# Two squared-ReLU MLPs of a two-block transformer kernel: up blocks alternated with down blocks of four output by four inner tiles

## The chip, the cores and the metric

The kernel runs on one core of a Trainium2 chip. The metric is the device time of the whole program in microseconds (us). TensorE is written PE, its weight loads PEld, VectorE DVE, ScalarE ACT, GpSimd POOL and SyncE SP, as in the profile.

## The reference: what is computed

Two transformer stages follow each other on 512 tokens of width 1024 in float32. The second stage puts 16 meta tokens ahead and has two layers; each layer ends with the MLP that this change is about:

```python
def _sqrelu_mlp(h, w_up, w_down):
    a = jax.nn.relu(jnp.einsum('bld,df->blf', h, w_up))
    return jnp.einsum('blf,fd->bld', a * a, w_down)
...
    for i in range(DEPTH_2):
        h = _rmsnorm(hres, norm_g[i, 0])
        ...
        hres = hres + _rmsnorm(m, norm_g[i, 1])
        h = _rmsnorm(hres, norm_g[i, 2])
        hres = hres + _rmsnorm(_sqrelu_mlp(h, w_up[i], w_down[i]), norm_g[i, 3])
```

The hidden width is 4096, so `w_up` is 1024 by 4096 and `w_down` 4096 by 1024.

## The kernel before

**Tiles.** Activations lie transposed: 128 features on the partitions, tokens along the free axis. The width 1024 is KD = 8 tiles, the hidden width 4096 is FF2 = 32 tiles. The first of the two MLPs (called MLP2 in names: `B_MLP2`, `P_MLP2`, and l = 0) runs on 514 tokens, each tile in two matmuls of 256 and 258 columns; the second (MLP3, l = 1) on 512 tokens, one matmul of 512 columns. Each float32 product is made of three fp32r matmuls: high weight by high input, high by low, low by high (L314 to L316 in `project`).

**The weight stream.** All weights come as one stream of blocks of 1 MB, 16 tiles of 128 by 128 each. For block b, SP starts the load into slot b % 2 of `w_raw`. ACT copies it to `w_hi` (L285, `act_hi` and `act_next`), once PE has finished block b - 2 (semaphore `ps_full`). DVE subtracts to make `w_lo` (L296, `dve_lo`), which counts `wlo`, and PE starts block b when `wlo` is at least b + 1. Each MLP is 32 blocks.

**A block.** An up block makes two hidden tiles out of eight inner tiles; a down block makes two output tiles out of eight hidden tiles of a chunk. Each takes one pair of PSUM tiles; pairs alternate between two slots, of two tiles each (`banks(slot, o)`). `pair_of(b)` is the number of the first pair of block b. PE counts `ps_full` when a tile is complete, DVE counts `ps_free` when it has read one.

**A chunk.** An MLP is NCH2 = 4 chunks, each of four up blocks and then four down blocks. After an up block DVE takes the two tiles out of PSUM with ReLU and the norm's factor (L1640). ACT squares them (L1041) and copies them to the high part (L1045), and DVE subtracts to make the low part (L1645), which counts `hid_lo`. After a down block DVE adds its two tiles to the accumulator `acc` in SBUF (L1657). POOL has set `acc` to zero ahead of each MLP (`zero_acc`, L674). The last block of a chunk is done tile after tile (`by_tile`), the others alternate between their two tiles.

**Order.** Every engine runs its own program in the order in which it is written; semaphores tie the engines together. ACT's program has, for each up block, the cast of the next weight block, then the squares and copies of this one. So has DVE's: `dve_lo` of the next block, then the two reads from PSUM, then the two low parts. After each MLP comes `act_post`, `dve_post` and `pe_post_stat`: squares of `acc`, their sum over features (POOL adds the first seven, PE sums over partitions), the root, and the addition to `h`.

Of the kernel before, what the change touches and what calls it, by code (L numbers as in the profile page):

```python
# [8 lines left out]
P = 128  # L9
D = 1024  # L10
KD = D // P
S = 512
META = 16
# [26 lines left out]
NBLK = B_MLP3 + 8 * NCH2  # L40
MANY = {B_UQ: 4, B_UKV: 4, B_PLEP: 4, B_OUT2: 4}
EARLY = 6
# [24 lines left out]
def build(nc, wstream, xT, metaT, pT, pos, small, lam, out):  # L67
# [3 lines left out]
    with ctx:  # L71
# [39 lines left out]
        def tt(k, n=T, rows=P):  # L111
            return tmp[0:rows, k * T:k * T + n]
# [178 lines left out]
        def act_next(act, i):  # L291
            act_hi(act, i % 2, i // 2 + 1, used(i - 2) if i >= 2 else None)
# [339 lines left out]
        def _(pool):  # L632
# [60 lines left out]
            zero_acc(2)  # L693
# [4 lines left out]
            zero_acc(4)  # L698
# [4 lines left out]
        def _(act):  # L703
# [323 lines left out]
            def act_mlp(l, b0, p0, si, ntok):  # L1027
                def chunk(c, pi=None):
                    head = isinstance(c, int) and c == 0
                    for j in range(KD // 2):  # L1030
                        if head and j == 0:
                            act_next(act, b0 + 2)
                            act_root(act, si, p0 % 2, ntok, T - ntok)
                        elif not (head and j == 1):
                            act_hi(act, (b0 + j + 1) % 2, (b0 + j + 1) // 2 + 1 + 4 * c, 2 * (p0 + j) + 16 * c)
                        for o in range(2):
                            n = FF2 * l + 2 * j + o + 8 * c
                            act.wait_ge(ps_free, 2 * (p0 + j) + o + 1 + 16 * c)
                            if not (head and n < 2):
                                act.wait_ge(s("hid_lo"), n - 1)  # L1040
                            act.activation(tt(2 + o, ntok), tt(o, ntok), ACT.Square).then_inc(s("hid_a"), 1)  # L1041
                        for o in range(2):
                            n = FF2 * l + 2 * j + o + 8 * c
                            act.wait_ge(s("hid_a"), n + 1)
                            act.activation(a_hid(0, 2 * j + o)[:, 0:ntok], tt(2 + o, ntok), ACT.Copy).then_inc(s("hid_hi"), 1)  # L1045
                    for j in range(4, 8):
                        if not (pi == 5 and j == 7):
                            act_hi(act, (b0 + j + 1) % 2, (b0 + j + 1) // 2 + 1 + 4 * c, 2 * (p0 + j) + 16 * c)
                        if pi is not None and j > 4:
                            post_squares(act, pi, j - 5, p0 + 4 + 8 * c, ntok, T - ntok)  # L1050
                return chunk
            mlp = act_mlp(0, B_MLP2, P_MLP2, 6, NLATE)
            mlp(0)
            with act.Fori(1, NCH2 - 1) as c:
                mlp(c)
            mlp(NCH2 - 1, 3)
            act_post(act, 3, P_CONV - 4, NLATE, LATE, nxt_c0=LATE, between=lambda: act_next(act, B_CONV + 1))
# [22 lines left out]
            mlp = act_mlp(1, B_MLP3, P_MLP3, 10, S)  # L1080
            mlp(0)
            with act.Fori(1, NCH2 - 1) as c:
                mlp(c)
            mlp(NCH2 - 1, 5)
            act_post(act, 5, P_MLP3 + 8 * NCH2 - 4, S, META)
# [3 lines left out]
        def _(dve):  # L1089
# [534 lines left out]
            def dve_mlp(l, b0, p0, si, ntok):  # L1624
                r = rr[:, 0, T - ntok:T]

                def chunk(c, last=False):
                    head = isinstance(c, int) and c == 0
                    for j in range(KD // 2):
                        if head and j == 0:  # L1630
                            dve_lo(dve, b0 + 2, b0 % 2)
                        elif not (head and j == 1):
                            dve_lo(dve, b0 + j + 1 + 8 * c, (b0 + j + 1) % 2)
                        if head and j == 0:
                            dve_rstd(dve, si, ntok, T - ntok)
                            dve.wait_ge(rstd, si + 1)
                        for o in range(2):
                            n = 2 * (p0 + j) + o + 1 + 16 * c
                            dve.wait_ge(ps_full, n)
                            dve.scalar_tensor_tensor(tt(o, ntok), banks((p0 + j) % 2, o, ntok), 0.0,  # L1640
                                                     r, op0=ALU.max, op1=ALU.mult).then_inc(ps_free, 1)
                        for o in range(2):
                            n = FF2 * l + 2 * j + o + 8 * c
                            dve.wait_ge(s("hid_hi"), n + 1)
                            dve.tensor_tensor(a_hid(1, 2 * j + o)[:, 0:ntok], tt(2 + o, ntok),  # L1645
                                              a_hid(0, 2 * j + o)[:, 0:ntok].bitcast(f32), ALU.subtract).then_inc(s("hid_lo"), 1)
                    if head:
                        dve.wait_ge(acc_zero, 2 + l)
                    for j in range(4, 8):
                        if not (last and j == 7):  # L1650
                            dve_lo(dve, b0 + j + 1 + 8 * c, (b0 + j + 1) % 2)
                        for o in range(2):
                            n = 2 * (p0 + j) + o + 16 * c
                            dve.wait_ge(ps_full, n + 1)
                            dve.wait_ge(ps_free, n)
                            dst = ac(2 * (j - 4) + o)[:, T - ntok:T]
                            dve.tensor_tensor(dst, dst, banks((p0 + j) % 2, o, ntok), ALU.add).then_inc(ps_free, 1)  # L1657
                return chunk
            mlp = dve_mlp(0, B_MLP2, P_MLP2, 6, NLATE)
            mlp(0)  # L1660
            with dve.Fori(1, NCH2) as c:
                mlp(c)
# [36 lines left out]
            mlp = dve_mlp(1, B_MLP3, P_MLP3, 10, S)  # L1699
            mlp(0)  # L1700
            with dve.Fori(1, NCH2 - 1) as c:
                mlp(c)
            mlp(NCH2 - 1, last=True)
# [4 lines left out]
        def _(pe):  # L1708
# [494 lines left out]
            def pe_mlp(l, b0, p0, zi, si, ntok):  # L2203
                def chunk(c):
                    head = isinstance(c, int) and c == 0
                    for j in range(8):
                        pe.wait_ge(wlo, b0 + j + 1 + 8 * c)
                        if j < 4:
                            ready = z_ready_for(pe, zi) if head and j == 0 else None
                        else:  # L2210
                            ready = (lambda k: pe.wait_ge(s("hid_lo"), FF2 * l + k + 1 + 8 * c)) if j == 4 else None
                        project(pe, (b0 + j) % 2, (p0 + j) % 2, 0, KD, z_part if j < 4 else hid_part, ntok,
                                2 * (p0 + j - 1) + 16 * c, ready, j == 7,
                                (lambda: pe_stat(pe, si, p0 % 2, ntok, T - ntok)) if head and j == 1 else None)
                return chunk
            mlp = pe_mlp(0, B_MLP2, P_MLP2, 4, 6, NLATE)
            mlp(0)
            with pe.Fori(1, NCH2) as c:
                mlp(c)
# [11 lines left out]
            mlp = pe_mlp(1, B_MLP3, P_MLP3, 6, 10, S)  # L2231
            mlp(0)
            with pe.Fori(1, NCH2) as c:
                mlp(c)
# [4 lines left out]
def pack_weights(w_in, w_uq, w_ukv, w_out, w_gate, w_up, w_down, w_ple_proj, w_ple_gate, w_in_2, w_out_2, w_up_2, w_down_2):  # L2239
# [56 lines left out]
    def mlp(up, down):  # L2296
        for c in range(NCH2):
            columns(up[:, c * D:(c + 1) * D])
            columns(down[c * D:(c + 1) * D])
# [64 lines left out]
```

## Time and profile before

| | |
|---|---|
| time, median of 3 runs | 2021.13 us (2018.09 to 2021.14) |
| profiled execution, first to last instruction | 2017.0 us |
| PE busy | 1934.1 us, 96% of the span |
| DVE busy | 1052.6 us, 52% |
| ACT busy | 680.2 us, 34% |
| POOL busy | 171.3 us, 8% |
| PE's mean granted clock | 0.984 of full speed |
| first MLP of this change | 1067 to 1430 us of the span |
| second MLP of this change | 1647 to 1998 us |

The profiled execution has no total of its own beside its span. The span runs from the first instruction to the last, and is 4.1 us below the median of the timed runs, so this much lies around it. The two MLPs take 714 us, a little over a third of the span.

### The profile page before, as it was taken

The page shows a single profiled execution, that of the slowest core. Times are in us where ns is not written, and L with a number is a line of the kernel's source. Part 1 is how long each engine was busy: PE and PEld are TensorE (multiplying, and loading weights), DVE is VectorE, ACT ScalarE, POOL GpSimd, SP SyncE. Part 2 cuts the span into 40 slices and gives each one's busy share as a digit, 9 for nine tenths or more (in the row PEclk, how much of TensorE's full clock was granted, in tenths as well). Part 3 has the DMA queues.
Part 4 walks back from the last instruction along what each step waited for, and adds up shares of the span by engine and source line. Part 5 has one row for each costly group of instructions (what it writes and reads, how often), then busy time and mean ns, then how long its engine had stood idle before and what let it go on. Part 6 is the DMA issues. An engine that isn't in the chain of part 4 may idle for free.

```text
span 2017.0 us, 27467 instructions
## 1 busy us (share of the span) xinstructions
PE 1934.1 (96%) x11390; PEld 1685.0 (84%) x11390; DVE 1052.6 (52%) x1482; ACT 680.2 (34%) x960; POOL 171.3 (8%) x129
## 2 busy tenths in 40 slices
PE   7999889999999999999989999999899989999996
PEld 6876777888888788989889999999899868888885
DVE  7677646434434776666655343434655464343343
ACT  4555433212223344443434132223322243223131
POOL 3000033000000220000022000001300130000002
PEclk9999989999999999999999999999899999999998
DMA  5120121322222221111121222222222212222221
GB/s 178 70 98 22 53 84 63 105 84 105 98 90 104 81 87 63 43 43 48 59 84 63 93 96 84 104 83 87 72 92 84 105 63 91 97 98 90 102 85 42
DMA packets 26050, 166.05 MB, mean 82 GB/s; under 512 B 3808, under 2 KB 4064, under 8 KB 6624
## 3 DMA queue, kind: packets, MB, share of 16 engines
q1 hardware_dynamic: 25232, 163.52, 22.8%
q8 instruction: 72, 1.18, 0.2%
q10 hardware_dynamic: 720, 1.14, 0.2%
q14 instruction: 26, 0.21, 0.0%
HBM read 162.55 MB, written 2.10 MB: 82 GB/s over the span
## 4 chain that ended last, share of the span: by engine, by line
PE 85%; DVE 10%; ACT 2%; issue 2%; DMA 0%; POOL 0%; SPq 0%; ACTq 0%; DVEq 0%; POOLq 0%
PE ps L314 23%; PE ps L315 23%; PE ps L316 23%; PE ps L1997 2%; DVE ps L471 2%; PE ps L1998 2%; PE ps L1999 2%; DVE h L484 2%; PE ps L2051 1%; DVE z_lo L422 1%; DVE w_lo L296 1%; PE ps L1711 1%; PE ps L2105 1%; PE ps L1713 1%; PE ps L1712 1%
## 5 line engine op out<-in xcount | busy, mean ns | idle before, releaser
L314 PE MATMUL ps<-z_hi,w_hi 128*128 128x256 f32 (+1 forms) x1632 | 567.0, 347 | 32.7 <-DVE z_lo L422 29.7
L315 PE MATMUL ps<-z_lo,w_hi 128*128 128x256 f32 (+1 forms) x1632 | 562.9, 345 | 0.0
L316 PE MATMUL ps<-z_hi,w_lo 128*128 128x256 f32 (+1 forms) x1632 | 562.0, 344 | 0.0
L296 DVE TENSOR_TENSOR w_lo<-w_raw,w_hi 128x2048 fp32r<-128x2048 f32 x151 | 346.1, 2292 | 162.6 <-ACT w_hi L285 162.5
L285 ACT ACTIVATE w_hi<-w_raw 128x2048 fp32r<-128x2048 f32 x151 | 287.8, 1906 | 395.8 <-PE ps L316 382.9
L314 PE MATMUL ps<-arena,w_hi 128*128 128x512 f32 (+1 forms) x1140 | 390.1, 342 | 3.5 <-issue 1.9
L315 PE MATMUL ps<-arena,w_hi 128*128 128x512 f32 (+1 forms) x1140 | 390.3, 342 | 0.0
L316 PE MATMUL ps<-arena,w_lo 128*128 128x512 f32 (+1 forms) x1140 | 389.6, 342 | 0.0
L314 PEld LDWEIGHTS ps<-z_hi,w_hi 128*128 128x128 f32 x1632 | 312.7, 192 | 79.4 <-issue 24.0
L316 PEld LDWEIGHTS ps<-z_hi,w_lo 128*128 128x128 f32 x1632 | 312.4, 191 | 38.7
L315 PEld LDWEIGHTS ps<-z_lo,w_hi 128*128 128x128 f32 x1632 | 313.0, 192 | 37.3 <-issue 0.7
L314 PEld LDWEIGHTS ps<-arena,w_hi 128*128 128x128 f32 x1140 | 216.1, 190 | 32.8 <-issue 4.0
L316 PEld LDWEIGHTS ps<-arena,w_lo 128*128 128x128 f32 x1140 | 216.3, 190 | 26.2
L315 PEld LDWEIGHTS ps<-arena,w_hi 128*128 128x128 f32 x1140 | 216.3, 190 | 25.5
L1657 DVE TENSOR_TENSOR acc<-acc,ps 128x514 f32<-128x514 f32 (+1 forms) x64 | 44.1, 689 | 190.6 <-PE ps L316 188.1
L402 POOL COPY ssum<-sq 128x512 f32<-128x512 f32 (+2 forms) x12 | 16.5, 1372 | 1419.2 <-ACT sq L394 1192.5
L405 POOL TENSOR_TENSOR ssum<-ssum,sq 128x512 f32<-128x512 f32 (+2 forms) x78 | 121.7, 1561 | 128.5 <-ACT sq L394 124.5
L1997 PE MATMUL ps<-z_hi,w_hi 128*128 128x264 f32 x384 | 116.7, 304 | 3.4 <-DVE acc L1492 1.8
L1041 ACT ACTIVATE tmp<-tmp 128x514 f32<-128x514 f32 (+1 forms) x64 | 40.5, 634 | 228.8 <-DVE tmp L1640 226.8
L1640 DVE SCALAR_TENSOR_TENSOR tmp<-ps,rr 128x514 f32<-128x514 f32 (+1 forms) x64 | 44.1, 692 | 128.3 <-PE ps L316 127.8
L1998 PE MATMUL ps<-z_lo,w_hi 128*128 128x264 f32 x384 | 109.3, 285 | 0.0
L1999 PE MATMUL ps<-z_hi,w_lo 128*128 128x264 f32 x384 | 108.8, 283 | 0.0
(299 smaller groups left out, 2040.3 us busy)
## 6 DMA issues: line engine op xcount, KB each, us to landing
w_raw<-wstream SPq DMA_DIRECT2D x151, 1024.0 KB, 4.8
out<-h SPq DMA_DIRECT2D x8, 256.0 KB, 2.0
w_raw<-wstream SPq DMA_DIRECT2D x2, 512.0 KB, 6.7
h<-xT ACTq DMA_DIRECT2D x4, 256.0 KB, 7.2
h<-xT SPq DMA_DIRECT2D x4, 256.0 KB, 6.7
rope_cs<-pT SPq DMA_DIRECT2D x1, 512.0 KB, 5.5
acc<-pos SPq DMA_DIRECT2D x1, 256.0 KB, 10.9
acc<-lam SPq DMA_DIRECT2D x1, 128.0 KB, 10.3
```

Source lines behind the costliest of these rows:

```text
L285: act.activation(w_hi[:, slot, :], w_raw[:, slot, :], ACT.Copy).then_inc(whi, 1)
L296: dve.tensor_tensor(w_lo[:, slot, :], w_raw[:, slot, :], w_hi[:, slot, :].bitcast(f32), ALU.subtract).then_inc(wlo, 1)
L314: pe.matmul(dst, wh, zh, start=(k == 0), stop=False)
L315: pe.matmul(dst, wh, zl, start=False, stop=False)
L316: last = pe.matmul(dst, wl, zh, start=False, stop=(k == nk - 1))
L405: pool.tensor_tensor(ssum[:, c0:c0 + ntok], ssum[:, c0:c0 + ntok], sq[:, k % 2, c0:c0 + ntok], ALU.add).then_inc(summed, 1)
L1041: act.activation(tt(2 + o, ntok), tt(o, ntok), ACT.Square).then_inc(s("hid_a"), 1)
L1640: dve.scalar_tensor_tensor(tt(o, ntok), banks((p0 + j) % 2, o, ntok), 0.0, r, op0=ALU.max, op1=ALU.mult).then_inc(ps_free, 1)
L1657: dve.tensor_tensor(dst, dst, banks((p0 + j) % 2, o, ntok), ALU.add).then_inc(ps_free, 1)
L1997: pe.matmul(dst, wh, zh, start=(k == 0), stop=False)
L1998: pe.matmul(dst, wh, zl, start=False, stop=False)
L1999: last = pe.matmul(dst, wl, zh, start=False, stop=(k == KD - 1))
```

## The change

The stream of weights of the two MLPs is put in another order, and the code that consumes it with it. An MLP is still 16 up blocks (`UPS`) and 16 down blocks. The order is now up 0, up 1, then up i and down i - 2 in turn for i = 2 to 15, then down 14 and down 15 (`up_block`, `down_block`). A down block now makes four output tiles (half of the width) out of four hidden tiles, in place of two out of eight; it is done tile after tile, and takes two pairs of PSUM tiles (`MANY`). Each output tile is thus brought to `acc` eight times in place of four; the first two down blocks copy, the others add, and POOL's two memsets of `acc` are gone. The hardware loops over chunks (`Fori`) are gone too; all 32 blocks are written out. Here is the core, without ACT's and DVE's parts that the rows below show in order:

```diff
+UPS = FF2 // 2
+def up_block(i):
+    return i if i < 2 else 2 * i - 2
+def down_block(q):
+    return 2 * q + 3 if q < UPS - 2 else q + UPS
 MANY = {B_UQ: 4, B_UKV: 4, B_PLEP: 4, B_OUT2: 4}
+MANY.update({b + down_block(q): 2 for b in (B_MLP2, B_MLP3) for q in range(UPS)})
...
-            zero_acc(2)
...
-            zero_acc(4)
...
+                for i in range(2, UPS):
+                    act_next(act, b0 + up_block(i) + 1)
+                    act_next(act, b0 + up_block(i) + 2)
+                    square_and_split(i)
+                act_next(act, b0 + 2 * UPS - 1)
+                p_out = pair_of(b0 + 2 * UPS - 2)
+                post_squares(act, pi, 0, p_out, ntok, T - ntok)
+                post_squares(act, pi, 1, p_out, ntok, T - ntok)
+                if pi != 5:
+                    act_next(act, b0 + 2 * UPS)
+                post_squares(act, pi, 2, p_out, ntok, T - ntok)
...
+                def down(q):
+                    b = b0 + down_block(q)
+                    for t in range(4):
+                        n = 2 * pair_of(b) + t
+                        dve.wait_ge(ps_full, n + 1)
+                        dst, src = ac(4 * (q % 2) + t)[:, T - ntok:T], banks((pair_of(b) + t // 2) % 2, t % 2, ntok)
+                        if q < 2:
+                            dve.tensor_copy(dst, src).then_inc(ps_free, 1)
+                        else:
                             dve.wait_ge(ps_free, n)
+                            dve.tensor_tensor(dst, dst, src, ALU.add).then_inc(ps_free, 1)
...
+                for i in range(2, UPS):
+                    b = b0 + up_block(i)
+                    dve_lo(dve, b + 1, (b + 1) % 2)
+                    up(i)
+                    dve_lo(dve, b + 2, b % 2)
+                    down(i - 2)
+                dve_lo(dve, b0 + 2 * UPS - 1, (b0 + 1) % 2)
+                down(UPS - 2)
+                if l == 0:
+                    dve_lo(dve, b0 + 2 * UPS, b0 % 2)
+                down(UPS - 1)
...
+                def down(q):
+                    b, c = b0 + down_block(q), q // 2
+                    p = pair_of(b)
+                    pe.wait_ge(wlo, b + 1)
+                    pe.wait_ge(s("hid_lo"), FF2 * l + 4 * c + 4)
+                    for t in range(4):
+                        pe.wait_ge(ps_free, 2 * p + t - 1 if t > 1 else 2 * pair_of(b - 1))
+                        for k in range(4):
+                            at = (4 * t + k) * P
+                            wh, wl = w_hi[:, b % 2, at:at + P], w_lo[:, b % 2, at:at + P]
+                            for a, e in cuts_of(ntok):
+                                dst = banks((p + t // 2) % 2, t % 2, ntok)[:, a:e]
+                                zh, zl = (a_hid(x, 4 * (c % 2) + k)[:, a:e] for x in range(2))
+                                pe.matmul(dst, wh, zh, start=(k == 0), stop=False)
+                                pe.matmul(dst, wh, zl, start=False, stop=False)
+                                last = pe.matmul(dst, wl, zh, start=False, stop=(k == 3))
+                        last.then_inc(ps_full, 1)
```

ACT's program, first MLP, before: the end of the up blocks of the first chunk. L285 is the cast of a weight block, L1041 the squares, L1045 the copies to the high part.

```order
490 L285 ACTIVATE w_hi<-w_raw 128x2048 [waits ps_full,raw_in1]
491 L1041 ACTIVATE tmp<-tmp 128x514 [waits hid_lo,ps_free] x2
492 L1045 ACTIVATE arena<-tmp 128x514 [waits hid_a] x2
493 L285 ACTIVATE w_hi<-w_raw 128x2048 [waits ps_full,raw_in0]
494 L1041 ACTIVATE tmp<-tmp 128x514 [waits hid_lo,ps_free] x2
495 L1045 ACTIVATE arena<-tmp 128x514 [waits hid_a] x2
```

The same place in the changed kernel, where L299 is the cast, L1046 the squares and L1049 the copies (lines of the changed kernel).

```order
490 L299 ACTIVATE w_hi<-w_raw 128x2048 [waits ps_full,raw_in1]
491 L299 ACTIVATE w_hi<-w_raw 128x2048 [waits ps_full,raw_in0]
492 L1046 ACTIVATE tmp<-tmp 128x514 [waits hid_lo,ps_free] x2
493 L1049 ACTIVATE arena<-tmp 128x514 [waits hid_a] x2
494 L299 ACTIVATE w_hi<-w_raw 128x2048 [waits ps_full,raw_in1]
495 L299 ACTIVATE w_hi<-w_raw 128x2048 [waits ps_full,raw_in0]
496 L1046 ACTIVATE tmp<-tmp 128x514 [waits hid_lo,ps_free] x2
```

Two casts now stand ahead of each up block's squares. The second of them is of the block two after the up block, so it waits for the end of that up block itself.

DVE's program, first MLP, before: the last up block and the first down blocks of the first chunk. L296 is a block's low part, L1640 reads hidden tiles from PSUM, L1645 makes their low parts, L1657 adds to `acc`.

```order
968 L296 TENSOR_TENSOR w_lo<-w_raw,w_hi 128x2048 [waits whi]
969 L1640 SCALAR_TENSOR_TENSOR tmp<-ps,rr 128x514 [waits ps_full] x2
970 L1645 TENSOR_TENSOR arena<-tmp,arena 128x514 [waits hid_hi] x2
971 L296 TENSOR_TENSOR w_lo<-w_raw,w_hi 128x2048 [waits whi,acc_zero]
972 L1657 TENSOR_TENSOR acc<-acc,ps 128x514 [waits ps_free,ps_full] x2
973 L296 TENSOR_TENSOR w_lo<-w_raw,w_hi 128x2048 [waits whi]
974 L1657 TENSOR_TENSOR acc<-acc,ps 128x514 [waits ps_free,ps_full] x2
```

One turn of up i and down i - 2 in the changed kernel (L310 is the low part of a block, L1636 reads hidden tiles, L1640 makes low parts, L1653 adds to `acc`).

```order
980 L310 TENSOR_TENSOR w_lo<-w_raw,w_hi 128x2048 [waits whi]
981 L1636 SCALAR_TENSOR_TENSOR tmp<-ps,rr 128x514 [waits ps_full] x2
982 L1640 TENSOR_TENSOR arena<-tmp,arena 128x514 [waits hid_hi] x2
983 L310 TENSOR_TENSOR w_lo<-w_raw,w_hi 128x2048 [waits whi]
984 L1653 TENSOR_TENSOR acc<-acc,ps 128x514 [waits ps_free,ps_full] x4
```

A down block has four reads of PSUM in place of two, and all four stand behind the low parts of the hidden tiles and behind the low part of the next weight block.

## Rows read from the trace of the kernel before

**Rows 1.** The page: span, and busy time of each engine.

```profile
span 2017.0 us, 27467 instructions
PE 1934.1 (96%) x11390; PEld 1685.0 (84%) x11390; DVE 1052.6 (52%) x1482; ACT 680.2 (34%) x960; POOL 171.3 (8%) x129
```

**Rows 2.** The chain that ended last, by engine.

```profile
PE 85%; DVE 10%; ACT 2%; issue 2%; DMA 0%; POOL 0%; SPq 0%; ACTq 0%; DVEq 0%; POOLq 0%
```

**Rows 3.** Windows over the MLPs: length, PE, PEld, DVE, ACT, POOL busy, clock, DMA.

```profile
1067.00:1430.00 363.00, 361.97 (x3020) 361.58 (x3020) 141.03 (x131) 101.75 (x111) 19.37 (x10) 1.00 0.25 90
1647.00:1998.40 351.40, 350.04 (x1511) 283.27 (x1511) 138.16 (x130) 99.35 (x106) 17.77 (x10) 1.00 0.24 84
```

**Rows 4.** Timeline of ACT in the first MLP: start, us, instruction, idle before.

```profile
1187.20 1.35 ACT L1041 ACTIVATE tmp<-tmp 128x514 f32<-128x514 f32 x2 [7.29 <-DVE tmp L1640]
...
1210.15 1.92 ACT L285 ACTIVATE w_hi<-w_raw 128x2048 fp32r<-128x2048 f32 x1 [7.27 <-PE ps L316]
1221.63 1.92 ACT L285 ACTIVATE w_hi<-w_raw 128x2048 fp32r<-128x2048 f32 x1 [9.56 <-PE ps L316]
1233.11 1.92 ACT L285 ACTIVATE w_hi<-w_raw 128x2048 fp32r<-128x2048 f32 x1 [9.56 <-PE ps L316]
1244.63 1.92 ACT L285 ACTIVATE w_hi<-w_raw 128x2048 fp32r<-128x2048 f32 x1 [9.60 <-PE ps L316]
1256.21 1.27 ACT L1041 ACTIVATE tmp<-tmp 128x514 f32<-128x514 f32 x2 [9.66 <-DVE tmp L1640]
1257.38 1.14 ACT L1045 ACTIVATE arena<-tmp 128x514 fp32r<-128x514 f32 x2
```

**Rows 5.** Timeline of DVE in the first MLP.

```profile
1189.11 1.30 DVE L1645 TENSOR_TENSOR arena<-tmp,arena 128x514 fp32r<-128x514 f32 x2 [1.22 <-ACT arena L1045]
1191.44 2.29 DVE L296 TENSOR_TENSOR w_lo<-w_raw,w_hi 128x2048 fp32r<-128x2048 f32 x1 [1.03 <-ACT w_hi L285]
...
1209.44 1.49 DVE L1657 TENSOR_TENSOR acc<-acc,ps 128x514 f32<-128x514 f32 x2 [4.23 <-PE ps L316]
...
1238.87 0.69 DVE L1657 TENSOR_TENSOR acc<-acc,ps 128x514 f32<-128x514 f32 x1 [1.51 <-PE ps L316]
...
1258.03 1.30 DVE L1645 TENSOR_TENSOR arena<-tmp,arena 128x514 fp32r<-128x514 f32 x2 [1.22 <-ACT arena L1045]
```

**Rows 6.** Timeline of PE where one up block ends and the next begins.

```profile
1186.87 0.29 PE L316 MATMUL ps<-z_hi,w_lo 128*128 128x258 f32 x1
1186.99 0.28 PE L314 MATMUL ps<-z_hi,w_hi 128*128 128x256 f32 x1
```

**Rows 7.** Timeline of ACT at the end of the first MLP.

```profile
1416.93 1.92 ACT L285 ACTIVATE w_hi<-w_raw 128x2048 fp32r<-128x2048 f32 x1 [8.52 <-PE ps L316]
1418.75 1.14 ACT L394 ACTIVATE sq<-acc 128x514 f32<-128x514 f32 x2
```

**Rows 8.** Timeline of ACT in the second MLP, down blocks.

```profile
1785.50 1.92 ACT L285 ACTIVATE w_hi<-w_raw 128x2048 fp32r<-128x2048 f32 x1 [6.93 <-PE ps L316]
1796.63 1.92 ACT L285 ACTIVATE w_hi<-w_raw 128x2048 fp32r<-128x2048 f32 x1 [9.22 <-PE ps L316]
```

**Rows 9.** Timeline of PE, a start after a short wait, at full clock.

```profile
1640.79 0.50 PE L314 MATMUL ps<-z_hi,w_hi 128*128 128x512 f32 x1 [0.47 <-DVE z_lo L422]
1641.12 0.39 PE L315 MATMUL ps<-z_lo,w_hi 128*128 128x512 f32 x1
1641.36 0.40 PE L316 MATMUL ps<-z_hi,w_lo 128*128 128x512 f32 x1
```

**Rows 10.** Timeline of PE: its idle times of 1.8 to 3 us at full clock.

```profile
36.84 0.79 PE L314 MATMUL ps<-z_hi,w_hi 128*128 128x512 f32 x1 [2.90 <-DVE w_lo L296]
191.53 0.50 PE L1711 MATMUL ps<-w_hi,arena 128*128 128x512 f32 x1 [1.86 <-DVE arena L1284]
687.60 0.47 PE L314 MATMUL ps<-arena,w_hi 128*128 128x512 f32 x1 [1.93 <-issue]
751.92 0.36 PE L1997 MATMUL ps<-z_hi,w_hi 128*128 128x264 f32 x1 [1.83 <-DVE acc L1492]
```

**Rows 11.** Windows around them: length, five engines busy, granted clock, DMA.

```profile
36.00:41.00 5.00, 4.16 (x11) 3.32 (x12) 3.78 (x5) 2.43 (x2) 0.00 (x0) 0.66 0.57 206
188.00:193.00 5.00, 3.13 (x14) 2.10 (x12) 3.82 (x7) 3.63 (x7) 0.00 (x0) 1.00 0.00 0
685.00:693.00 8.00, 6.07 (x20) 4.56 (x20) 7.93 (x13) 1.84 (x3) 0.00 (x0) 0.79 0.01 2
749.00:755.00 6.00, 4.17 (x34) 3.99 (x34) 4.68 (x6) 1.26 (x2) 0.00 (x0) 1.00 0.00 0
```

**Rows 12.** Timeline of POOL in the first MLP: the memset, and the last sum.

```profile
1070.55 3.62 POOL L674 MEMSET acc<- 128x4224 f32 x1
...
1424.07 1.30 POOL L405 TENSOR_TENSOR ssum<-ssum,sq 128x514 f32<-128x514 f32 x1 [0.31 <-ACT sq L394]
```

More of the change, by code:

```diff
@@ L1025, in _ @@
             act_post(act, 2, P_OUT2 + 3, NLATE, LATE, nxt_c0=LATE, between=lambda: act_next(act, B_MLP2 + 1))
[L1027 to L1057, printed above, removed]
+            def act_mlp(l, b0, p0, si, ntok, pi):
+                def square_and_split(i):
+                    for o in range(2):
+                        n = FF2 * l + 2 * i + o
+                        act.wait_ge(ps_free, 2 * pair_of(b0 + up_block(i)) + o + 1)
+                        if 2 * i + o >= 2:
+                            act.wait_ge(s("hid_lo"), n - 1)
+                        act.activation(tt(2 + o, ntok), tt(o, ntok), ACT.Square).then_inc(s("hid_a"), 1)
+                    for o in range(2):
+                        act.wait_ge(s("hid_a"), FF2 * l + 2 * i + o + 1)
+                        act.activation(a_hid(0, (2 * i + o) % 8)[:, 0:ntok], tt(2 + o, ntok), ACT.Copy).then_inc(s("hid_hi"), 1)
+                act_next(act, b0 + 2)
+                act_root(act, si, p0 % 2, ntok, T - ntok)
+                square_and_split(0)
+                square_and_split(1)
+                for i in range(2, UPS):
[9 more added lines that the diff above has]
+                post_squares(act, pi, 2, p_out, ntok, T - ntok)
@@ L1059, in _ @@
+            act_mlp(0, B_MLP2, P_MLP2, 6, NLATE, 3)
+            act_post(act, 3, pair_of(B_CONV) - 4, NLATE, LATE, nxt_c0=LATE, between=lambda: act_next(act, B_CONV + 1))
             for m in range(4):
@@ L1658, in dve_mlp, with up @@
[L1658 to L1662, printed above, removed]
+                def up(i):
+                    b = b0 + up_block(i)
+                    for o in range(2):
+                        dve.wait_ge(ps_full, 2 * pair_of(b) + o + 1)
+                        dve.scalar_tensor_tensor(tt(o, ntok), banks(pair_of(b) % 2, o, ntok), 0.0, r, op0=ALU.max, op1=ALU.mult).then_inc(ps_free, 1)
+                    for o in range(2):
+                        n, k = FF2 * l + 2 * i + o, (2 * i + o) % 8
+                        dve.wait_ge(s("hid_hi"), n + 1)
+                        dve.tensor_tensor(a_hid(1, k)[:, 0:ntok], tt(2 + o, ntok), a_hid(0, k)[:, 0:ntok].bitcast(f32),
+                                          ALU.subtract).then_inc(s("hid_lo"), 1)
@@ L1698, in _ @@
             dve_post(dve, 4, S, META, nxt_c0=META, early=lambda: dve_lo(dve, B_MLP3 + 1, (B_MLP3 + 1) % 2))
[L1699 to L1703, printed above, removed]
+            dve_mlp(1, B_MLP3, P_MLP3, 10, S)
             dve_post(dve, 5, S, META)
@@ L2203, in pe_mlp @@
             def pe_mlp(l, b0, p0, zi, si, ntok):
[L2204 to L2214, printed above, removed]
@@ L2220, in _ @@
+                up(0, z_ready=z_ready_for(pe, zi))
+                up(1, middle=lambda: pe_stat(pe, si, p0 % 2, ntok, T - ntok))
+                for i in range(2, UPS):
+                    up(i)
+                    down(i - 2)
+                down(UPS - 2)
+                down(UPS - 1)
+            pe_mlp(0, B_MLP2, P_MLP2, 4, 6, NLATE)
             pe_post_stat(pe, 3, NLATE, LATE)
@@ L2296, in mlp, with up_tiles, down_tiles @@
     def mlp(up, down):
-        for c in range(NCH2):
-            columns(up[:, c * D:(c + 1) * D])
-            columns(down[c * D:(c + 1) * D])
+        def up_tiles(i):
+            block(col(up, 2 * i * P), col(up, (2 * i + 1) * P))
+        def down_tiles(q):
+            c, half = divmod(q, 2)
+            rows = down[4 * c * P:(4 * c + 4) * P]
+            block(*[col(rows, (4 * half + t) * P) for t in range(4)])
+        up_tiles(0)
+        up_tiles(1)
+        for i in range(2, UPS):
+            up_tiles(i)
+            down_tiles(i - 2)
+        down_tiles(UPS - 2)
+        down_tiles(UPS - 1)
     mlp(w_up_2[0], w_down_2[0])
```

59 lines of the change are left out of this document (14 added, 45 removed).

## Prediction

> **What bounds the kernel now.** I read the page first, then the chain that ended last, then windows over the two MLPs, and then the timelines of ACT, DVE and PE around the end of an up block. The page says that PE is busy in 96% of the span [rows 1], and the chain goes through PE in 85% [rows 2]. In the two MLPs it is more than that. In the stretch of the first, 363.0 us, PE is busy for 361.97 us, in that of the second, 351.4 us, for 350.04 us, both at a granted clock of 1.00, while DVE works for 141 and 138 us and ACT for about 100 [rows 3]. So PE has 2.4 us of idle time in 714 us, and the reader should see two things. Nothing that removes waits here can bring more than these 2.4 us. And whatever makes PE wait is added in full to the time, since nothing later in the program can hide it.
>
> **What stays.** The bytes of weights, the number of matmuls and their shapes are the same. The new down block works tile after tile. The nearest row for that is the last block of a chunk: the casts at 1233.11 and 1244.63 start at the two ends of one such block, 11.52 us apart, against 11.48 us for the blocks ahead [rows 4]. All 32 down blocks are now of this kind, where 8 were: at most 24 x 0.04 = 1 us, which I leave out of the sum. POOL's two memsets go. The first, 3.62 us, lies beside full PE work [rows 12, 3]: nothing. The loop instructions go too, and their cost is inside the 2.4 us. DVE gets 64 more accumulations of 0.69 us [rows 5], 44 us in all; DVE is at 40% in these stretches, so as work they are hidden. What matters is where they stand in DVE's order.
>
> **The new wait, in the first MLP.** Ahead of its third tile (t = 2) a down block waits until `ps_free` is 2p + 1. This is reached only when DVE has added the block's own tile 0 to `acc`. Let E be the moment at which the up block before it is complete, as ACT and DVE see it. These steps stand ahead of that addition:
> - ACT starts the cast of the block after the down block at E, since it waits for that up block. In the order of before the squares came first, and the cast after them. The cast lasts 1.92 us, and the next instruction starts 1.82 us after it [rows 7].
> - Two squares: the copies start 1.17 us after the first of them [rows 4].
> - DVE's low parts start 0.65 us after the copies (1258.03 against 1257.38) and take 1.30 us [rows 4, 5].
> - Only then DVE turns to the low part of the weight block, whose cast has long been done: 2.29 us. Then the addition of tile 0, 0.69 us [rows 5].
>
> The sum is 1.82 + 1.17 + 0.65 + 1.30 + 2.29 + 0.69 = 7.92 us, with two hand-overs of 0.03 us 7.98, and PE can resume 0.05 us later, at E + 8.03. When would PE want to start tile 2? A block takes 11.48 us [rows 4]. The next block's first matmul starts at 1186.99, and ACT's square at 1187.20 shows the end of the block before, so a block begins at E - 0.21 [rows 4, 6]. Two tiles later is E - 0.21 + 5.74 = E + 5.53. The wait is 2.50 us. A start after a wait costs a little more: 0.33 us to the second matmul where 0.24 is usual [rows 9], so 0.1 us. That is 2.6 us for each down block. The wait ahead of tile 3 is met in time: tile 1 is added at E + 8.7, tile 3 starts at E + 11. So is the next up block's need for its weights, whose low part is ready at E + 7.3.
>
> This happens in the turns i = 2 to 15, 14 times: 14 x 2.6 = 36.4 us. The stall delays no link of the next turn, so it comes back each time at the same size.
>
> **In the second MLP** a block takes 11.13 us [rows 8] and the other steps are as long, within 0.03 us. PE wants tile 2 at E - 0.2 + 5.57 = E + 5.37, and gets it at E + 8.02: 2.65 us, with the start 2.75, times 14 = 38.5 us.
>
> **The two down blocks at the end.** Down 14 has no up block before it; its tile 0 is added after a cast, a low part and the addition, 1.92 + 2.29 + 0.69 = 4.9 us, ahead of 5.5. Down 15 of the first MLP stands on DVE behind the low part of the block that follows the MLP, whose cast ACT starts after the squares of `acc` tiles 0 to 3: 0.69 + 0.63 + 1.9 + 2.29 + 0.69 = 6.2 us after down 14, against 5.5. That is 0.8 us with the start. The tail after the last matmul stays: the last tile's addition, square and column sum. POOL's sum of tile 6 starts some 1.4 us ahead of the end of the last block and took 1.30 us there [rows 12]. Sum of the waits: 36.4 + 38.5 + 0.8 = 75.7 us.
>
> **What the waits do to the clock.** In the trace PE had four idle times between 1.8 and 3 us while its clock was full [rows 10]. After those of 1.83 and 1.86 us the granted clock stayed at 1.00, the 2.4 GHz level. After those of 1.93 and 2.90 us it fell to the 1.2 GHz level for a while: mean clock 0.66 over 5 us and 0.79 over 8 us, both of which are (1 - clock) x length = 1.7 us of matmul time lost [rows 11]. The new waits of 2.5 and 2.65 us lie between the two that fell. But these are two cases, and the two that did not fall are only 0.07 us shorter, so length alone may not decide. From nothing (0 us) to every time (28 x 1.7 = 47.6 us) all is open; I take three in four, 21 x 1.7 = 35.7 us, as the nearer rows fell. The Trainium skill has a case like it, in "TensorE: Matmul & The Clock Gate", section "A second HAM failure mode: psum-queue depth-cycling": a kernel that idles shortly between groups of matmuls as it cycles through PSUM oscillates between the two clocks and loses throughput by it. By that rule the waits cost more than their own length, and the sum would be 2145 with every wait followed by it, where the waits alone give 2097; no stretch of this trace shows it in a regular cadence.
>
> The span of the profiled execution is 2017.0 us and should become 2017.0 + 75.7 + 35.7 = 2128.4; with the 4.1 us around it the median 2021.1 becomes 2132.5.
>
> **Rivals.**
> 1. The waits come and the clock never falls: 2021.1 + 75.7 = 2097. The two idle times of 1.83 and 1.86 us speak for it, the other two against. 12%.
> 2. Every wait is followed by the slow clock: 2021.1 + 75.7 + 47.6 = 2144. 14%. A little more (to 2150) if ACT or DVE are slower beside each other than in the rows.
> 3. The wait isn't on the path: DVE adds tile 0 before E + 5.5. For that 2.5 us of the 8 must be missing, for example if the low parts did not wait for the cast and the squares. DVE's and ACT's orders speak against it. Then the kernel gives 2021 with an uncertainty of some 2 us: the alternation itself changes nothing, since PE was full. 5%.
> 4. Faster. Down blocks tile after tile could run closer to the array's rate: 96 matmuls in 11.48 us are 0.120 us each, while 257 columns at 2.4 GHz are 0.107 us. If the 12 matmuls in a row on one tile did away with this, 16 blocks would gain 16 x 1.2 = 20 us in the first MLP, and about 14 us in the second (48 in 11.13 us, 0.232 us against 0.213). It decides only if the waits are absent too, or shorter than 1.2 us; then 1987 at best. The chunk's last block, 11.52 against 11.48 us, speaks against it. 3%.
> 5. The wait is there but smaller than worked out, by some part of the chain that overlaps, so 1 to 2 us each, with or without the clock: 2050 to 2090. 6%.
>
> The forecast, waits of 2.6 to 2.75 us with the slow clock after some but not all, has 60%.
>
> **How the numbers follow.** The predicted time is that of the forecast, 2132 us. With rivals 1 and 2 its cases run from 2097 to 2144; with a few us for the steps' own spread the range is 2092 to 2150, which leaves out rivals 3 to 5. A change within 0.2%, 4 us, can't be told from none here. Slower by more than that: the forecast and rivals 1, 2 and 5, 92%. Within it: rival 3, 5%. Faster: 3%.
>
> **What would show it.** In the profile after, PE should have 28 idle times of 2.5 to 2.7 us, released by DVE's addition to `acc` (its copy in the first two down blocks), each in the middle of a down block, one turn of about 25.6 us apart or 1.7 more. ACT's cast should start at the end of each up block and the squares 1.8 us later. The first MLP should take 38 us more in waits, the second 39. The mean granted clock in both, 1.00 now, should be about 0.95; 1.00 means rival 1. I am wrong at the first step if PE's idle time in the MLPs stays below 10 us, and at the clock if the matmuls behind the waits keep their spacing of 0.12 and 0.23 us. DVE's busy time should rise by about 44 us.

## The result and the profile after

The changed kernel takes 2112.81 us (median of 4 runs, 2111.58 to 2114.3), the kernel before 2021.14 us beside it: ratio 1.0454, 95% interval 1.0441 to 1.0467, so 91.7 us slower. The forecast was 2132 us in a range of 2092 to 2150.

The page and the windows over the two MLPs of the changed kernel answer to [rows 1] and [rows 3]. The windows' columns are the same as there.

```profile
span 2112.0 us, 27197 instructions
PE 1971.7 (93%) x11390; PEld 1710.0 (81%) x11390; DVE 1091.8 (52%) x1546; ACT 677.9 (32%) x960; POOL 156.3 (7%) x127
```

```profile
1070.00:1480.00 410.00, 380.68 (x3014) 377.15 (x3014) 160.21 (x163) 99.76 (x108) 11.07 (x9) 0.96 0.23 80
1702.00:2093.30 391.30, 360.31 (x1500) 286.52 (x1498) 155.88 (x159) 96.91 (x104) 8.35 (x7) 0.97 0.22 76
```

Before, PE had 2.4 us of idle time in the two MLPs together. Now it has 29.3 and 31.0 us, and the clock, which was 1.00, is 0.96 and 0.97. The number of matmuls is the same. DVE works 39 us more, where 44 were forecast: the 64 further reads of PSUM do take 0.69 us each, but records that overlap count once as busy time, and in this order the low parts and the first addition of each turn overlap by 0.09 and 0.08 us (rows below), an estimated 28 x 0.17 = 4.8 us. So the time is lost in two ways, idle PE and a slower PE. The chain of waits in the changed kernel says who ends PE's idle time (waiting engine, what it waited for, us in total, times, longest):

```profile
PE ps L2226 <- DVE acc L1653: 50.8, 25, 2.2
...
PE ps L2226 <- DVE acc L1650: 8.4, 4, 2.2
```

L2226 is the line of a down tile's first matmul, L1653 the addition to `acc`, and L1650 the copy of the first two down blocks. These 29 waits, 59.2 us, are the 28 of the forecast and the short one in the last down block of the first MLP.

The timelines show one turn. First DVE's and ACT's instructions of the first MLP in the changed kernel, answering to [rows 4, 5]. ACT's casts at 1229.14 and 1244.44 start at the ends of an up block and of the down block behind it.

```profile
1228.37 1.41 DVE L1636 SCALAR_TENSOR_TENSOR tmp<-ps,rr 128x514 f32<-128x514 f32 x2 [6.47 <-PE ps L330]
1232.66 1.30 DVE L1640 TENSOR_TENSOR arena<-tmp,arena 128x514 fp32r<-128x514 f32 x2 [2.88 <-ACT arena L1049]
1233.87 2.29 DVE L310 TENSOR_TENSOR w_lo<-w_raw,w_hi 128x2048 fp32r<-128x2048 f32 x1
1236.08 1.48 DVE L1653 TENSOR_TENSOR acc<-acc,ps 128x514 f32<-128x514 f32 x2
```

```profile
1203.88 1.91 ACT L299 ACTIVATE w_hi<-w_raw 128x2048 fp32r<-128x2048 f32 x1 [9.56 <-PE ps L330]
1217.66 1.92 ACT L299 ACTIVATE w_hi<-w_raw 128x2048 fp32r<-128x2048 f32 x1 [9.78 <-PE ps L2228]
1229.14 1.91 ACT L299 ACTIVATE w_hi<-w_raw 128x2048 fp32r<-128x2048 f32 x1 [9.56 <-PE ps L330]
...
1230.96 1.14 ACT L1046 ACTIVATE tmp<-tmp 128x514 f32<-128x514 f32 x2
1232.01 1.14 ACT L1049 ACTIVATE arena<-tmp 128x514 fp32r<-128x514 f32 x2
...
1244.44 1.92 ACT L299 ACTIVATE w_hi<-w_raw 128x2048 fp32r<-128x2048 f32 x1 [11.29 <-PE ps L2228]
```

And PE at the third tile of that down block:

```profile
1234.53 0.28 PE L2228 MATMUL ps<-arena,w_lo 128*128 128x258 f32 x1
1236.81 0.39 PE L2226 MATMUL ps<-arena,w_hi 128*128 128x256 f32 x1 [2.01 <-DVE acc L1653]
1237.04 0.28 PE L2227 MATMUL ps<-arena,w_hi 128*128 128x256 f32 x1
...
1238.13 0.41 PE L2228 MATMUL ps<-arena,w_lo 128*128 128x256 f32 x1
1238.35 0.42 PE L2226 MATMUL ps<-arena,w_hi 128*128 128x258 f32 x1
```

The last rows are at the lower clock: the spacing of the matmuls, 0.12 us, has become 0.21. The reader can take the price of a wait and that of a fall of the clock from ACT's rows. The down block from 1203.88 to 1217.66 had a wait and no fall of the clock: 13.78 us, which is 11.48 + 2.30. The one from 1229.14 to 1244.44 had both: 15.30 us, 1.52 us more. An idle time of 2.01 us thus costs 2.30 us. The profile counts idle time from the recorded end of a matmul, 0.28 us behind its start, where the next would have started after 0.12; the start behind the wait costs another 0.11 (0.23 to the second matmul), and a block done tile after tile 0.04: 2.01 + 0.16 + 0.11 + 0.04 = 2.32.

The same in the second MLP of the changed kernel:

```profile
1825.93 1.92 ACT L299 ACTIVATE w_hi<-w_raw 128x2048 fp32r<-128x2048 f32 x1 [9.22 <-PE ps L330]
1841.05 1.92 ACT L299 ACTIVATE w_hi<-w_raw 128x2048 fp32r<-128x2048 f32 x1 [11.12 <-PE ps L2228]
...
1903.19 1.92 ACT L299 ACTIVATE w_hi<-w_raw 128x2048 fp32r<-128x2048 f32 x1 [9.21 <-PE ps L330]
1916.77 1.92 ACT L299 ACTIVATE w_hi<-w_raw 128x2048 fp32r<-128x2048 f32 x1 [9.58 <-PE ps L2228]
```

A down block with the wait alone takes 13.58 us, 2.45 more than the 11.13 of [rows 8]; with a fall of the clock it takes 15.12, another 1.54. Windows of half a microsecond over both MLPs give the number of falls: behind 10 of the 14 waits in the first, and behind 6 of 14 in the second. The sum is 14 x 2.30 + 14 x 2.45 + 0.7 for the first MLP's last down block = 67.2 us of waits, and 10 x 1.52 + 6 x 1.54 = 24.4 us of clock: 91.6 us, against 91.7 measured.

### The profile page after: what moved, and what is told of

Same layout as the page of the kernel before. It is cut to its first block, busy times and chain, and to the rows that moved or that the text cites. A ratio compares the mean times of both kernels' runs of the same rounds, so it can differ in the third digit from the quotient of the medians.

```text
span 2112.0 us, 27197 instructions
## 1 busy us (share of the span) xinstructions
PE 1971.7 (93%) x11390; PEld 1710.0 (81%) x11390; DVE 1091.8 (52%) x1546; ACT 677.9 (32%) x960; POOL 156.3 (7%) x127
## 3 DMA queue, kind: packets, MB, share of 16 engines
q10 hardware_dynamic: 720, 1.14, 0.1%
## 4 chain that ended last, share of the span: by engine, by line
PE 76%; DVE 15%; ACT 5%; issue 4%; ACTq 0%; POOL 0%; DVEq 0%; POOLq 0%
PE ps L328 17%; PE ps L329 17%; PE ps L330 16%; PE ps L2226 4%; DVE w_lo L310 4%; PE ps L2228 4%; PE ps L2227 4%; PE ps L2001 2%; DVE ps L485 2%; PE ps L2002 2%; PE ps L2003 2%; DVE arena L1640 2%; ACT tmp L1046 2%; DVE h L498 1%; PE ps L2055 1%
## 5 line engine op out<-in xcount | busy, mean ns | idle before, releaser
L299 ACT ACTIVATE w_hi<-w_raw 128x2048 fp32r<-128x2048 f32 x151 | 288.2, 1909 | 698.5 <-PE ps L330 390.0
L310 DVE TENSOR_TENSOR w_lo<-w_raw,w_hi 128x2048 fp32r<-128x2048 f32 x151 | 346.0, 2291 | 136.8 <-ACT w_hi L299 136.7
L2226 PE MATMUL ps<-arena,w_hi 128*128 128x256 f32 (+2 forms) x768 | 259.3, 338 | 59.2 <-DVE acc L1653 50.8
L2227 PE MATMUL ps<-arena,w_hi 128*128 128x256 f32 (+2 forms) x768 | 256.6, 334 | 0.0
L2228 PE MATMUL ps<-arena,w_lo 128*128 128x256 f32 (+2 forms) x768 | 256.5, 334 | 0.0
L2226 PEld LDWEIGHTS ps<-arena,w_hi 128*128 128x128 f32 x768 | 155.3, 202 | 80.1 <-DVE acc L1653 58.7
L2228 PEld LDWEIGHTS ps<-arena,w_lo 128*128 128x128 f32 x768 | 155.0, 202 | 11.8
L2227 PEld LDWEIGHTS ps<-arena,w_hi 128*128 128x128 f32 x768 | 155.1, 202 | 11.4
L1653 DVE TENSOR_TENSOR acc<-acc,ps 128x514 f32<-128x514 f32 (+1 forms) x112 | 77.0, 687 | 157.5 <-PE ps L2228 154.5
L328 PE MATMUL ps<-arena,w_hi 128*128 128x512 f32 (+1 forms) x372 | 144.5, 388 | 4.1 <-issue 3.5
L329 PE MATMUL ps<-arena,w_hi 128*128 128x512 f32 (+1 forms) x372 | 144.1, 387 | 0.0
L330 PE MATMUL ps<-arena,w_lo 128*128 128x512 f32 (+1 forms) x372 | 143.3, 385 | 0.0
L1636 DVE SCALAR_TENSOR_TENSOR tmp<-ps,rr 128x514 f32<-128x514 f32 (+1 forms) x64 | 44.2, 693 | 172.8 <-PE ps L330 172.3
L419 POOL TENSOR_TENSOR ssum<-ssum,sq 128x512 f32<-128x512 f32 (+2 forms) x78 | 117.2, 1502 | 114.2 <-ACT sq L408 110.6
```

What stands on the lines that cost most here:

```text
L310: dve.tensor_tensor(w_lo[:, slot, :], w_raw[:, slot, :], w_hi[:, slot, :].bitcast(f32), ALU.subtract).then_inc(wlo, 1)
L328: pe.matmul(dst, wh, zh, start=(k == 0), stop=False)
L329: pe.matmul(dst, wh, zl, start=False, stop=False)
L330: last = pe.matmul(dst, wl, zh, start=False, stop=(k == nk - 1))
L419: pool.tensor_tensor(ssum[:, c0:c0 + ntok], ssum[:, c0:c0 + ntok], sq[:, k % 2, c0:c0 + ntok], ALU.add).then_inc(summed, 1)
L1636: dve.scalar_tensor_tensor(tt(o, ntok), banks(pair_of(b) % 2, o, ntok), 0.0, r, op0=ALU.max, op1=ALU.mult).then_inc(ps_free, 1)
```

## The experiments

**The least wait.** The theory was that the whole loss hangs on PE's wait for DVE's reading of the block's own tiles.

```diff
-                    project(pe, b % 2, pair_of(b) % 2, 0, KD, z_part, ntok, 2 * pair_of(b - 1), **more)
+                    project(pe, b % 2, pair_of(b) % 2, 0, KD, z_part, ntok, 2 * pair_of(b) - 2, **more)
...
-                        pe.wait_ge(ps_free, 2 * p + t - 1 if t > 1 else 2 * pair_of(b - 1))
+                        pe.wait_ge(ps_free, 2 * p + t - 3)
```

> The changed kernel with one edit: a tile of a down block waits only until the tile that used the same PSUM place before has been read (count 2p + t - 3 in place of 2p + t - 1 for the third and fourth tile), and an up block likewise. Theory (all of the loss comes from the wait for the block's own tile 0, and from the clock that falls after it): the 28 idle times of PE and the 16 stretches at the lower clock are gone, 2021 us, within 4 us of the kernel before. Rival (alternation, more accumulations or tile-after-tile blocks cost time of their own): clearly above, 2040 us or more.

Measured: 2020.56 us, ratio to the kernel before 0.9995 (0.9985 to 1.0004). The windows over both MLPs in this kernel (length, PE busy, granted clock, DMA) are full again:

```profile
1070.00:1430.00 360.00, 359.12 (x2992) 1.00 0.26 90
1652.00:2003.00 351.00, 350.02 (x1511) 1.00 0.25 84
```

The alternation, the doubled accumulations (DVE 1091.7 us busy here) and the tile-after-tile order cost nothing that can be measured.

The first edited line does not relax anything: it raises the up block's count by two. An up block writes to the places of tiles 0 and 1 of the down block ahead of it. In the changed kernel the wait of that down block's fourth tile had already made sure that both were read; with that wait relaxed the up block has to name them itself.

**The third tile's wait alone, and the fourth's alone.** The first of these kernels relaxes t = 2 and keeps t = 3 as changed; the second keeps t = 2 and gives all others the least wait, with the up block's count as in the first experiment.

```diff
-                        pe.wait_ge(ps_free, 2 * p + t - 1 if t > 1 else 2 * pair_of(b - 1))
+                        pe.wait_ge(ps_free, 2 * p + t - 1 if t > 2 else 2 * p - 1 if t > 1 else 2 * pair_of(b - 1))
```

> The changed kernel with the wait ahead of the third tile alone relaxed, to the tile that last used its place; the fourth tile still waits for the block's own tile 1. Theory (the whole loss hangs on the third tile's wait for tile 0): tile 1 is added at about E + 8.3 us, where the fourth tile would start at E + 8.4, so hardly a wait is left: 2021 to 2025 us. Rival (the fourth tile's wait takes the third's place): 28 waits of 1 us or more, 2050 us.

```diff
-                    project(pe, b % 2, pair_of(b) % 2, 0, KD, z_part, ntok, 2 * pair_of(b - 1), **more)
+                    project(pe, b % 2, pair_of(b) % 2, 0, KD, z_part, ntok, 2 * pair_of(b) - 2, **more)
...
-                        pe.wait_ge(ps_free, 2 * p + t - 1 if t > 1 else 2 * pair_of(b - 1))
+                        pe.wait_ge(ps_free, 2 * p + 1 if t == 2 else 2 * p + t - 3)
```

> The converse: the third tile waits for the block's own tile 0 as in the changed kernel, all other waits are the least. Theory: no different from the changed kernel, 2113 us, within 5 us. Rival (both waits share the loss): 2090 us or less.

Measured: 2027.99 us with the third tile's wait relaxed (ratio 1.0047, 1.0032 to 1.0061), and 2111.82 us with it kept (1.0455, 1.0439 to 1.0471). It is the third tile's wait. The second kernel also has the changed kernel's falls of the clock, 10 and 6. The first came out 3 us above what was expected. Its ACT rows show why: from one cast to the next a down block takes 11.69 us in the first MLP, where the kernel with the least wait has 11.52 (1214.74 to 1226.26), and 11.59 in the second, against 11.12 there (1790.8 to 1801.9). So the fourth tile's wait keeps about 0.2 us a time in the first MLP and nearly 0.5 us in the second, by all of these rows some 9 us in all. The medians differ by 7.3 us, and the interval of the ratio is 6 to 12 us.

```profile
1209.68 1.92 ACT L299 ACTIVATE w_hi<-w_raw 128x2048 fp32r<-128x2048 f32 x1 [9.56 <-PE ps L330]
1221.37 1.92 ACT L299 ACTIVATE w_hi<-w_raw 128x2048 fp32r<-128x2048 f32 x1 [7.69 <-PE ps L2228]
...
1720.88 1.92 ACT L299 ACTIVATE w_hi<-w_raw 128x2048 fp32r<-128x2048 f32 x1 [9.22 <-PE ps L330]
1732.47 1.92 ACT L299 ACTIVATE w_hi<-w_raw 128x2048 fp32r<-128x2048 f32 x1 [7.60 <-PE ps L2228]
```

**The chain ahead of tile 0's addition.** Three kernels change its length and leave every wait of PE as it is. In the first ACT squares before it casts.

```diff
                     act_next(act, b0 + up_block(i) + 1)
+                    square_and_split(i)
                     act_next(act, b0 + up_block(i) + 2)
-                    square_and_split(i)
```

> The changed kernel with ACT's order of before: squares and copies of an up block ahead of the cast of the block two later. The waits stay as in the changed kernel. Theory: tile 0 is added to the accumulator about 0.5 to 0.6 us earlier, PE's idle time shrinks from 2.0 and 2.2 us to about 1.5 and 1.6 us, 28 times: 15 us less, and if idle times of this length leave the clock up, as those of 1.56 and 1.83 us did in the kernel before, 27 us less again: 2070 us; with the clock falling as often as now 2097 us. Rival (the wait is not governed by this chain): unchanged, 2113 us.

Measured: 2075.22 us (1.0263, 1.0248 to 1.0279), 5 us above what was expected. The idle times are 1.48 and 1.66 us, and the clock stayed at 1.00 behind all 28; the windows shown hold 27 of them (chain of waits, then windows with PE busy and clock, of this kernel). A turn of two blocks takes 24.74 us in the first MLP and 24.18 in the second, 1.78 and 1.92 above two blocks without a wait, which is 52 of the 54 us.

```profile
PE ps L2226 <- DVE acc L1653: 38.0, 25, 1.7
```

```profile
1090.00:1450.00 360.00, 339.36 (x2804) 1.00 0.25 86
1690.00:2020.00 330.00, 308.45 (x1317) 1.00 0.25 86
```

In the second DVE adds tile 0 ahead of the weight block's low part (`down` takes the tiles to do as an argument).

```diff
+                    down(i - 2, range(1))
                     dve_lo(dve, b + 2, b % 2)
-                    down(i - 2)
+                    down(i - 2, range(1, 4))
```

> The changed kernel with DVE's order changed alone: the accumulation of a down block's tile 0 stands ahead of the low part of the next weight block. The waits of PE stay. Theory: the addition ends at about E + 5.45 us, where PE wants tile 2 at E + 5.5, so idle times of at most 0.2 us and no fall of the clock: 2021 to 2026 us. Rival (alternation or the number of accumulations costs): 2040 us or more.

Measured: 2026.38 us (1.0026, 1.0017 to 1.0035), at the upper end of what was expected. With one instruction of DVE moved, and PE's rule as strict as in the changed kernel, 86 of the 92 us are gone. The down block takes 11.59 us in the first MLP and 11.41 in the second, so little is left of the wait, and no fall of the clock.

In the third the chain is made longer by one DVE instruction, which computes nothing that is used.

```diff
+                    dve.tensor_tensor(tt(4, ntok), r, r, ALU.mult)
                     dve_lo(dve, b + 2, b % 2)
                     down(i - 2)
```

> The changed kernel with one more VectorE instruction of 0.69 us (a product into a free scratch tile) between the low parts of the hidden tiles and the low part of the next weight block, 28 times. Theory: it lies on the chain to tile 0's accumulation, so each idle time grows from 2.0 and 2.2 to about 2.65 and 2.8 us, 28 x 0.65 = 18 us more; and more of them than 16 are followed by the lower clock, 20 to 28, 7 to 20 us more: 2138 to 2151 us. If the number of falls doesn't depend on the length, 2131 us. Rival (DVE's order isn't on the path): 2113 us, since DVE is busy for only 40% of these stretches.

Measured: 2146.38 us (1.0618, 1.0601 to 1.0635), 33.6 us above the changed kernel for 28 x 0.69 = 19.3 us of instructions. Its waits and the instruction in its timeline:

```profile
PE ps L2227 <- DVE acc L1653: 65.3, 25, 2.8
...
PE ps L2227 <- DVE acc L1650: 10.8, 4, 2.8
```

```profile
1236.94 0.69 DVE L1663 TENSOR_TENSOR tmp<-rr 128x514 f32<-128x514 f32 x1
1237.54 2.29 DVE L310 TENSOR_TENSOR w_lo<-w_raw,w_hi 128x2048 fp32r<-128x2048 f32 x1
```

PE's idle time grew by 76.1 - 59.2 = 16.9 us. The clock fell behind 14 of 14 waits in the first MLP and 11 of 14 in the second, 9 more than in the changed kernel: 9 x 1.53 = 13.8 us. Together 30.7 of the 33.6 us. The counts are of the one profiled execution of each kernel, and those two were 28.1 us apart, so the sum is good to about 3 us.

**One MLP alone.** The least wait in the second MLP, the changed kernel's in the first. The up block's count, which goes with it, is edited for both; in the first the fourth tile's wait covers it.

```diff
-                    project(pe, b % 2, pair_of(b) % 2, 0, KD, z_part, ntok, 2 * pair_of(b - 1), **more)
+                    project(pe, b % 2, pair_of(b) % 2, 0, KD, z_part, ntok, 2 * pair_of(b) - 2, **more)
...
-                        pe.wait_ge(ps_free, 2 * p + t - 1 if t > 1 else 2 * pair_of(b - 1))
+                        pe.wait_ge(ps_free, 2 * p + t - 3 if l else 2 * p + t - 1 if t > 1 else 2 * pair_of(b - 1))
```

> The least wait of the first experiment in the second MLP alone; the first MLP keeps the changed kernel's waits. Theory: only the first MLP's share is left, 14 idle times of 2.0 us that cost 2.3 us each and 10 of them followed by a lower clock at 1.7 us, 2021 + 32 + 17 = 2070 us. If every stall were of one price in both MLPs it would be half of 92 us, 2067 us. Rival (the clock's share comes from elsewhere): 2053 us.

Measured: 2069.02 us (1.0236, 1.0220 to 1.0251), 9 falls behind 14 waits. 14 x 2.30 + 0.7 + 9 x 1.52 = 46.6 us, measured 47.6.

**The clock's share by itself.** PE works through the wait on matmuls whose result is overwritten.

```diff
+                        if t == 2:
+                            pe.wait_ge(ps_free, 2 * p - 1)
+                            a, e = cuts_of(ntok)[0]
+                            for _ in range(16 if l == 0 else 8):
+                                pe.matmul(banks((p + 1) % 2, 0, ntok)[:, a:e], w_hi[:, b % 2, 0:P], a_hid(0, 4 * (c % 2))[:, a:e], start=True, stop=True)
```

> The changed kernel, with PE's wait ahead of the third tile filled: 16 throw-away matmuls of 256 columns (first MLP) or 8 of 512 columns (second), about 1.9 us, written to the PSUM place of the third tile, which the real first matmul then overwrites. The wait itself stays. Theory: the 28 waits still end at the same moment, 2.2 to 2.4 us late each, but PE isn't idle ahead of their end and the clock stays up: only the clock's share goes, 16 x 1.7 = 27 us: 2086 us. Rival (the slow stretches come from something else than PE's idle time): 2113 us or more.

Measured: 2094.79 us (1.0366, 1.0348 to 1.0384), 18 us below the changed kernel and 9 above what was expected. The windows of this kernel show PE nearly full at full clock:

```profile
1090.00:1450.00 360.00, 358.78 (x2966) 1.00 0.25 86
1710.00:2070.00 360.00, 354.97 (x1518) 1.00 0.22 76
```

Its down blocks are those of the changed kernel without a fall: 1883.00 to 1896.61 in ACT's casts is 13.61 us, against 13.58. So the wait of 2.3 to 2.45 us is still there and the 16 falls are gone, 24.4 us. The edit gives some of that back: it also puts 1.9 us of extra matmuls into the last two down blocks of each MLP, where hardly a wait covers them. That is 4 x 1.9 us less the one wait of 0.7, about 7 us. ACT's rows show it for the first MLP: its last two distances between casts are 14.65 and 13.43 us here, 12.72 and 12.20 in the changed kernel, 3.2 us more. For the second it is worked out. The sum, 14 x 2.30 + 14 x 2.45 + 4 x 1.9 = 74.1 us, is within 0.3 us of what this kernel takes above the kernel before, so nothing is left for the clock.

**The small parts alone.** The kernel before with the MLPs' `Fori` loops replaced by Python's `range`, the memsets removed, and a copy in the first chunk.

```diff
-            with pe.Fori(1, NCH2) as c:
+            for c in range(NCH2):
                 mlp(c)
...
-                            dve.wait_ge(ps_free, n)
...
+                            if head:
+                                dve.tensor_copy(dst, banks((p0 + j) % 2, o, ntok)).then_inc(ps_free, 1)
```

> The kernel before with the change's small parts alone: loops over chunks written out, the first chunk's down blocks copy to the accumulator, no memsets. Theory: nothing on the path, 2021 us within 4 us. Rival (written-out code costs or gains): more than 4 us off.

Measured: 2019.84 us (0.9994, 0.9985 to 1.0002). Nothing, as expected.

## Why the prediction was right, point by point

**PE was full, so a wait is paid in full.** Right: 67.2 us of waits and 24.4 us of clock make up the 91.7 us, and with the least wait, where PE is full again, nothing is left.

**The new wait, its place and its number.** Right, and shown by the runs: relaxing the third tile's wait alone takes 85 of the 92 us, keeping it alone keeps them all, and an addition moved ahead of one low part removes it from the other side. The forecast's 28 are among the 29 waits in the chain of waits.

**Its size.** Too large: 2.6 and 2.75 us forecast, 2.30 and 2.45 measured, 75.7 against 67.2 us in sum; as idle times 2.5 to 2.7 us forecast, 2.01 and 2.19 in the profile. The term that was mis-sized is the chain, 7.98 us to the end of tile 0's addition. The rows give 1236.77 - 1229.14 = 7.63 us (the addition starts at 1236.08 and one takes 0.69). There are three causes. Instructions that stand back to back on one engine start before the recorded end of the one ahead, by 0.08 to 0.1 us: the weight block's low part 1.21 us after the hidden tiles' (forecast 1.30), the addition 2.21 us after that (forecast 2.29). The forecast had this overlap for the cast and, by taking a distance of starts, for the squares, but not for these two: 0.17 us. Two hand-overs of 0.03 us were added where there is none. And the distance from the squares to the copies, 1.17 us, was read where ACT had been idle ahead of the squares and they took 1.27 us; behind a cast they take 1.14, and the copies follow after 1.05. Together 0.17 + 0.06 + 0.12 = 0.35 us.

**The clock.** The mechanism was right, and filling the wait with work shows it: with PE held up as long but at work, no fall is left in the loop. Both of its numbers were too high. The forecast took three falls in four, 21, and 1.7 us each; there were 16 at 1.53 us, 24.4 us against 35.7. The price was off because (1 - clock) x length, 1.7 us, is half of the time at the lower clock, and would be the loss only if the spacing of the matmuls doubled; it goes from 0.12 to 0.21 us. So 3.4 us at the lower level lose 3.4 x (1 - 0.12 / 0.21), about 1.5 us. The number of falls had only four rows behind it, two each way. That the Trainium skill's second case of the oscillating clock applies ("TensorE: Matmul & The Clock Gate", section "A second HAM failure mode: psum-queue depth-cycling") was borne out at waits of this length: the clock went back and forth 16 times in two MLPs in which it had stood still before. With 28 idle times of 1.48 and 1.66 us, at the same places, it did not move at all, so the regular cadence alone does not do it. (The sum that the prediction gives there for a fall behind every wait, 2145, is the 2144 of its rival 2.)

**The end of each MLP.** Right: one short wait in the last down block of the first, 0.7 us for 0.8, and no change of the tail that the waits explain. The 4.1 us taken as lying around the span are something else, though the forecast does not suffer from it: in each execution here the time is 1.8 us above the span, and the rest is that the profiled execution of the kernel before was faster than the median.

**The rivals.** That the clock never falls (2097) and that it falls each time (2144) both lie in the range, and neither came: 16 of 28. The runs of 2075 us without a fall and 2146 with 25 are kernels of other lengths of wait. With the waits as they are and no fall the changed kernel would take 2113 - 24 = 2089 us, which is below the range; so the wide range owed its width to the clock, and the waits were over-priced in it. That tile 0 is added in time fell with the 28 idle times. That blocks done tile after tile run closer to the array's rate fell: 11.52 us in the kernel with the least wait, as in [rows 4].

## What to carry to other kernels

A wait for a buffer should name the reader that last used that very place, and no later one. When you relax one, look for another wait that it covered, as here the up block's. Here a count that was two higher than needed made PE wait for work queued behind a weight conversion, and cost 4.5%. Where an engine is full, look at each new wait on it for what stands ahead of the releasing instruction in the releaser's own order; DVE was busy for only 40% of these stretches and still late. When such a wait can't go, move the releasing instruction forward, and count a second price if the wait lets the clock fall. How often it will fall could not be read off the length of the wait here; the price of one fall could be read off rows that show one.

## What the runs showed of the hardware

Whether the granted clock falls behind a short wait of PE is not decided by the wait's length alone. Counted over the runs, in these two MLPs: none of 28 after idle times of 1.48 and 1.66 us; 10 and 9 of 14 after 2.01 us, in two kernels with the same waits in the first MLP; 6 of 14 after 2.19 us; 14 of 14 after 2.61 us; 11 of 14 after 2.79 us. Within one MLP a longer wait was followed by more falls: 0, then 9 or 10, then 14 in the first, and 0, 6 and 11 in the second. It is only from the first MLP to the second, whose matmuls have 512 columns in place of 256 and 258, that a longer wait goes with fewer. The place in the program does not decide it either. The kernel that keeps the third tile's wait alone has the same idle times and also 10 and 6 falls, but at other turns: behind the first of its waits, which ends at 1103.47, the clock falls, and behind the first one of the changed kernel, which ends at 1105.98, it does not (the first row is of that kernel, the second of the changed one):

```profile
1103.50:1107.50 4.00, 4.00 (x22) 4.00 (x23) 0.51 (x1) 0.00 (x0) 0.00 (x0) 0.61 0.79 262
1106.00:1110.00 4.00, 4.00 (x33) 4.00 (x34) 1.22 (x2) 0.00 (x0) 0.00 (x0) 1.00 0.76 262
```

The slower spacing also sets in at no fixed distance behind the wait: 0.5 us behind the one that ends at 1131.24, 1.5 us behind the one at 1184.78. So the moment at which the wait begins may play a part. No run set it on its own, and what decides stays open. The lower clock lasted 3.41 us each time, in the sum of the windows, and here is one fall of each MLP of the changed kernel (length, five engines busy, clock, DMA): twice 4 us at a mean clock of 0.57, with 23 matmuls of half a tile or 12 of a whole one.

```profile
1131.50:1135.50 4.00, 4.00 (x23) 4.00 (x23) 0.29 (x1) 0.00 (x0) 0.00 (x0) 0.57 0.80 262
1783.50:1787.50 4.00, 4.00 (x12) 3.09 (x11) 0.27 (x1) 0.00 (x0) 0.00 (x0) 0.57 0.56 233
```
